# Page groups of the sample attention in pairs: values of the last pair, both score blocks, then a dense quarter ahead of each of two turns

## What was changed

Groups 4 to 27 run as twelve pairs. The page buffers, the arithmetic and the fetch lists stay. The groups 28 to 31 stay single, but turn 27 is now ahead of scores 28. In the first four groups values 0 come after scores 3, and turn 3 ahead of values 2. ScalarE and VectorE have their lists reordered to match.

```diff
         def pe_s(pe):
-            for n in range(STEPS_S + 2):
+            pe_scores(pe, 1)
+            pe_own_turns(pe)
+            pe_turn(pe, 0)
+            pe_scores(pe, 2)
+            pe_turn(pe, 1)
+            pe_scores(pe, 3)
+            pe.wait_ge(ylo_ready, KT)
+            pe_values(pe, 0)
+            pe_values(pe, 1)
+            pe_gate1(pe, 0, 3)
+            pe_turn(pe, 2)
+            pe_own_values(pe)
+            pe_turn(pe, 3)
+            for j in PAIRED:
+                n = 2 * j
                 b, c = divmod(n, CHUNKS)
-                if 0 < n < STEPS_S:
-                    pe_scores(pe, n)
...
+                pe_values(pe, n - 2)
+                pe_values(pe, n - 1)
+                pe_scores(pe, n)
+                pe_scores(pe, n + 1)
+                if c == 2:
                     pe_out(pe, b - 1)
...
+                pe_gate1(pe, b, c)
+                pe_turn(pe, n)
+                pe_gate1(pe, b, c + 1)
+                pe_turn(pe, n + 1)
+            for n in ALONE:
+                pe_scores(pe, n)
+                pe_values(pe, n - 2)
+                if n == STEPS_S - 1:
+                    pe_out(pe, NB - 2)
+                if n > ALONE[0]:
                     pe_turn(pe, n - 1)
...
         def act_s(act):
...
+            for j in PAIRED:
+                n = 2 * j
                 b, c = divmod(n, CHUNKS)
-                if c == 0 and b:
+                if c == 0:
                     act_factor(act, b - 1)
...
+                act_exp(act, n)
+                act_exp(act, n + 1)
+                if c == 2:
                     act_y_s(act, b - 1)
...
+                act_turned_s(act, n)
+                act_turned_s(act, n + 1)
+                if c == 2:
+                    act_gate1(act, b)
...
         def dve_s(dve):
...
+            for j in PAIRED:
+                n = 2 * j
                 b, c = divmod(n, CHUNKS)
-                if 0 < n < STEPS_S:
-                    dve_scores(dve, n)
...
+                dve_scores(dve, n)
+                dve_scores(dve, n + 1)
+                if c == 0:
                     dve_factor(dve, link, b - 1)
-                if c == 1 and b:
                     dve_join(dve, link, b - 1)
-                if c == 3 and b:
+                else:
                     dve_y_s(dve, b - 1)
-                if c == 3:
                     dve_rank(dve, link, b)
```

More of the change, by code:

```diff
@@ L1778, in pe_gate1 @@
             pe_dense(pe, slot(n_gate1, i), xn_hi, xn_lo, part=(part * 2, part * 2 + 2))
+        PAIRED = range(2, (NB - 1) * CHUNKS // 2)
+        ALONE = range((NB - 1) * CHUNKS, STEPS_S)
         def pe_s(pe):
-            for n in range(STEPS_S + 2):
-                b, c = divmod(n, CHUNKS)
-                if 0 < n < STEPS_S:
-                    pe_scores(pe, n)
[L1785 to L1789, removed]
-                    pe_out(pe, b - 1)
[L1791 to L1797, removed]
-                    pe_turn(pe, n - 1)
[L1799 to L1802, removed]
+            pe_scores(pe, 1)
[13 more added lines that the diff above has]
+                n = 2 * j
+                b, c = divmod(n, CHUNKS)
+                pe_values(pe, n - 2)
[3 more added lines that the diff above has]
+                if c == 2:
+                    pe_out(pe, b - 1)
+                pe_gate1(pe, b, c)
[8 more added lines that the diff above has]
+                if n > ALONE[0]:
+                    pe_turn(pe, n - 1)
+            pe_gate1(pe, NB - 1, 0)
+            pe_turn(pe, STEPS_S - 1)
+            pe_values(pe, STEPS_S - 2)
+            pe_gate1(pe, NB - 1, 1)
+            pe_values(pe, STEPS_S - 1)
             pe_gate1(pe, NB - 1, 2)
@@ L1853, in act_s @@
             act.activation(own[:], own[:], ACT.Exp).then_inc(own_exp, 1)
-            for n in range(STEPS_S + 1):
+            act_exp(act, 0)
+            act_exp(act, 1)
+            act.wait_ge(own_t, 1)
+            act.activation(pt_own[:].rearrange("p i r -> p (i r)"), own_turn, ACT.Copy).then_inc(own_tc, 1)
+            act_turned_s(act, 0)
+            act_exp(act, 2)
+            act_turned_s(act, 1)
+            act_exp(act, 3)
+            act_turned_s(act, 2)
+            act.wait_ge(own_pv, 1)
+            act.activation(own_out[:], dps[:, spare, :, 0:NB // 2 * 64], ACT.Copy).then_inc(own_done, 1)
+            act_turned_s(act, 3)
+            act_gate1(act, 0)
+            for j in PAIRED:
+                n = 2 * j
                 b, c = divmod(n, CHUNKS)
-                if c == 0 and b:
+                if c == 0:
                     act_factor(act, b - 1)
-                if c == 3 and b:
+                act_exp(act, n)
+                act_exp(act, n + 1)
+                if c == 2:
                     act_y_s(act, b - 1)
[L1860 to L1865, removed]
-                    act_turned_s(act, n - 1)
[L1867 to L1871, removed]
+                act_turned_s(act, n)
+                act_turned_s(act, n + 1)
+                if c == 2:
+                    act_gate1(act, b)
+            act_factor(act, NB - 2)
+            for n in ALONE:
+                if n == STEPS_S - 1:
+                    act_y_s(act, NB - 2)
+                act_exp(act, n)
+                if n > ALONE[0]:
+                    act_turned_s(act, n - 1)
+            act_factor(act, NB - 1)
+            act_turned_s(act, STEPS_S - 1)
             act_y_s(act, NB - 1)
@@ L1933, in dve_s @@
             link = chains["dve"]
-            for n in range(STEPS_S + 2):
-                b, c = divmod(n, CHUNKS)
-                if 0 < n < STEPS_S:
-                    dve_scores(dve, n)
[L1938 to L1941, removed]
+            dve_scores(dve, 1)
+            dve_scores(dve, 2)
+            dve.wait_ge(own_exp, 1)
+            link(dve.tensor_reduce(ssum[:, :, 8], own[:], AX, ALU.add))
+            dve_scores(dve, 3)
+            dve_rank(dve, link, 0)
+            for j in PAIRED:
+                n = 2 * j
+                b, c = divmod(n, CHUNKS)
+                dve_scores(dve, n)
+                dve_scores(dve, n + 1)
+                if c == 0:
                     dve_factor(dve, link, b - 1)
-                if c == 1 and b:
                     dve_join(dve, link, b - 1)
-                if c == 3 and b:
+                else:
                     dve_y_s(dve, b - 1)
-                if c == 3:
                     dve_rank(dve, link, b)
+            for n in ALONE:
+                dve_scores(dve, n)
+                if n == ALONE[0]:
+                    dve_factor(dve, link, NB - 2)
+                if n == ALONE[1]:
+                    dve_join(dve, link, NB - 2)
+                if n == STEPS_S - 1:
+                    dve_y_s(dve, NB - 2)
+                    dve_rank(dve, link, NB - 1)
+            dve_factor(dve, link, NB - 1)
+            dve_join(dve, link, NB - 1)
             dve_y_s(dve, NB - 1)
```

## The program it belongs to

```python
    def body(inp):
        qb, kb, vb, pt = inp
        k_past = cache_k[layer, pt].reshape(past, KV_HEADS, hd)
...
        gate = jnp.einsum("grtd,ngd->grtn", qh.astype(jnp.float32).reshape(KV_HEADS, GQA_REP, t, hd), k_mean).reshape(h, t, n_full)
        _, sel = lax.top_k(gate, topk)
...
        return _moba_core(qh, k_sel, v_sel, sel_ok, k_own, v_own, own_ok)
...
    merged = (gs[:, :, 0] * (y_ssd @ lw["w_ssd_out"]) + gs[:, :, 1] * (y_att @ lw["w_attn_out"])
              + gs[:, :, 2] * (y_mem @ lw["w_mem_out"]))
```

## Where the time went without the edit

| what | value |
|---|---|
| time, median of 3 | 1735.63 us |
| the profiled execution, and its span | 1731.93 us, 1730.2 us |
| the stage of the page groups | about 805 to 932 us of the span |
| busy share of TensorE, whole span | 97% |
| TensorE busy in 836 to 896 us | 12.00 us of every 12 us |
| granted clock in these stretches | 1.00 |
| DMA engines' busy share in them, and rate | 0.84 to 0.96, 287 to 321 GB/s |
| the highest rate of a 12 us stretch (812 to 824) | 372 GB/s at 0.99 |
| one page (256 KB), issue to landing | 2.7 / 4.2 / 6.5 us (least, median, most) |
| split of a weight tile on GpSimd (from 880.71 us) | 1.04 us, then 2.81 us |
| one score matmul | 0.59 to 0.64 us, four of them 1.08 us |

### Its profile

The page is one execution under the profiler, slowest core; times in us unless marked ns, Lnnn a source line. Parts: engine busy times, 40 slices in busy tenths (PEclk is TensorE's granted clock), DMA queues, the critical chain, the costliest instruction groups (busy, mean ns, idle before and its releaser), DMA issues.

```text
span 1730.2 us, 35163 instructions
## 1 busy us (share of the span) xinstructions
PE 1677.5 (97%) x13633; PEld 1547.5 (89%) x13633; DVE 1050.6 (61%) x1811; ACT 664.6 (38%) x1845; POOL 819.2 (47%) x923
## 2 busy tenths in 40 slices
PE   7999999999999999999999999999999999999997
PEld 7888888899988999776777998889999999999997
DVE  7787788722885324777655632222347997788564
ACT  5466556613564101566442113321124441443231
POOL 6655455555554566222454543336674135115335
PEclk9999999999999999999999999999999999999998
DMA  4212331323223223114995365522222222321223
GB/s 171 73 62 101 114 107 56 103 80 118 89 74 113 99 85 122 38 49 151 315 305 196 121 228 199 206 106 86 77 83 93 81 85 74 110 69 67 98 74 113
DMA packets 53740, 198.53 MB, mean 115 GB/s; under 512 B 6353, under 2 KB 7378, under 8 KB 50002
## 3 DMA queue, kind: packets, MB, share of 16 engines
q1 hardware_dynamic: 42050, 134.84, 23.5%
q10 hardware_dynamic: 7056, 46.85, 7.2%
q0 software_dynamic: 4480, 14.68, 2.6%
HBM read 180.43 MB, written 15.92 MB: 113 GB/s over the span
## 4 chain that ended last, share of the span: by engine, by line
PE 69%; DVE 19%; ACT 6%; issue 3%; DMA 1%; POOL 1%; POOLq 0%; DVEq 0%; SPq 0%; ACTq 0%
PE dps L214 27%; PE dps L219 13%; PE dps L234 10%; DVE cout L938 4%; PE dps L2591 3%; PE dps L2595 2%; PE psLE L1728 1%; DVE fout L2859 1%; DVE fout L2858 1%; DVE nmax L1568 1%; PE psY L1751 1%; ACT cs_rhs L722 1%; ACT bm L749 1%; PE psLE L2182 1%; DVE w_lo L2945 1%
## 5 line engine op out<-in xcount | busy, mean ns | idle before, releaser
L3038 POOL TENSOR_TENSOR w_lo<-w_raw,w_hi 128x256 fp32r<-128x256 f32 x596 | 498.7, 867 | 12.4
L3034 POOL TENSOR_SCALAR w_hi<-w_raw 128x1024 fp32r<-128x1024 f32 x149 | 165.7, 1112 | 548.2 <-PE dps L234 266.2
L214 PE MATMUL dps<-xn_hi,w_hi 128*128 128x288 f32 x1504 | 326.0, 298 | 0.0
L214 PE MATMUL dps<-xn_lo,w_hi 128*128 128x288 f32 x1504 | 319.6, 294 | 0.0
L214 PEld LDWEIGHTS dps<-xn_lo,w_hi 128*128 128x128 f32 x1504 | 244.4, 189 | 0.0
L214 PEld LDWEIGHTS dps<-xn_hi,w_hi 128*128 128x128 f32 x1504 | 241.5, 188 | 1.7 <-issue 0.2
L219 PE MATMUL dps<-xn_hi,w_lo 128*128 128x288 f32 x1504 | 215.6, 296 | 0.0
L219 PEld LDWEIGHTS dps<-xn_hi,w_lo 128*128 128x128 f32 x1504 | 205.8, 189 | 0.0
L234 PE MATMUL dps<-xn_hi,w_hi 128*128 128x288 f32 x624 | 142.7, 310 | 4.0 <-DVE xn_lo L376 3.1
L234 PE MATMUL dps<-xn_hi,w_lo 128*128 128x288 f32 x624 | 134.0, 296 | 0.0
L234 PE MATMUL dps<-xn_lo,w_hi 128*128 128x288 f32 x624 | 133.6, 296 | 0.0
(11 more groups left out here) (468 smaller groups left out, 3255.3 us busy)
## 6 DMA issues: line engine op xcount, KB each, us to landing
w_raw<-wstream_dram SPq DMA_DIRECT2D x209, 512.0 KB, 3.5
pages<-kv_pages_dram SPq DMA_DIRECT2D x72, 256.0 KB, 4.4
pages<-kv_pages_dram POOLq DMA_DIRECT2D x56, 256.0 KB, 4.0
st_in<-state_t_dram ACTq DMA_DIRECT2D x8, 1024.0 KB, 5.1
ssm_s_dram<-st_in ACTq DMA_DIRECT2D x8, 1024.0 KB, 4.2
kc<-mem_kt_dram ACTq DMA_DIRECT2D x4, 2048.0 KB, 8.8
vc<-mem_v_dram ACTq DMA_DIRECT2D x3, 2048.0 KB, 9.6
w_more<-wstream_dram SPq DMA_DIRECT2D x8, 512.0 KB, 4.4
```

Source lines behind the costliest of these rows:

```text
L214: pe.matmul(dps[:, par, b, 0:cw], w_hi[:, par, k * P:(k + 1) * P], a[:, k, c0:c0 + cw], start=(k == 0 and j == 0), stop=False)
L3034: pool.tensor_scalar(w_hi[:, par, :], w_raw[:, par, :], 1.0, 1.0, ALU.mult, ALU.mult).then_inc(w_hi_done, 1)
L3038: ins = pool.tensor_tensor(w_lo[:, par, at], w_raw[:, par, at], w_hi[:, par, at].bitcast(F32), ALU.subtract)
```

## Measured

New time over old: 1.004, so close to no change.

The changed kernel took 1742.18 us (median of 8 runs, 1737.43 to 1744.16), the kernel before beside it 1735.09 us (8 runs, 1731.5 to 1736.21). The ratio is 1.004, interval 1.003 to 1.005: about 7 us slower. The two profiled executions took 1743.86 and 1731.93 us.

What follows compares the result with a forecast made beforehand. TensorE, busy without a gap, was taken to bound the kernel where the change acts. The terms, -5 + 3 + 1 + 1 to 3 us, came to about zero: 1735.3 us, with 1730 to 1741.5 us 8 times in 10.

Steps and rivals of the forecast that it cites:

- Values 0 behind scores 3: In the first four groups, values 0 moved after scores 3 were to cost about 0.5 us.
- Fewer width changes: On TensorE, three changes of weight width a pair instead of six, some 0.14 us each: 5 us saved over twelve pairs.
- The second values wait for their copy: In each pair TensorE waits for the copy before the second values: 0.2 to 0.3 us a pair, 3 us in all.
- The odd fetch behind a weight split: Once a sequence GpSimd's 3.9 us split leaves about 5.5 us for a 6.0 us fetch: 0.5 us, six times, partly hidden.
- Turn 27 ahead of the last four groups: At the end of the stage, turn 27 ahead of the latency-bound last four groups was to cost about 0.5 us.
- The range's slow end: Page fetches, in bursts, come 1 to 1.5 us late in each sequence on top of the waits: 1741 us.

## Looking back

### Why the prediction was wrong

The forecast was no change, 1735.3 us; the kernel got 7 us slower (ratio 1.004, 1.003 to 1.005), just above the range. The main cause of the measured outcome is that the pages of the odd groups, which GpSimd fetches, land too late in the new order: TensorE waited 9.0 us for pages where it had waited 1.5, and 4.24 us of it in one place, in front of the scores of group 5 at the entry of the stage, with 1.4 us of slow clock behind. With the entry alone put back the kernel took 1737.7 us (ratio 1.0026, 1.0011 to 1.0042), and with that and GpSimd's weight split put behind the page fetch 1736.0 us (1.0005, 0.9995 to 1.0014), against 1742.2 us paired and about 1735 us before. So the two together account for the loss.

- **Values 0 behind scores 3 cost about 0.5 us: this is the step that failed.** The prediction gave this move 0.5 us without a row for it and did not follow the buffer that values 0 free. The fetch of group 5 waits for values 0. It started 2.8 us later in the stage, together with the fetch of group 6 and with a weight tile behind that, where before it had a lead of 1.9 us. It took 9.8 us to the scores instead of 8.5 us, and the new order wants scores 5 right behind scores 4. The result is the wait of 4.24 us, and after that idle time the granted clock was 0.61 and 0.54 for 4 us, which cost 1.4 us more. The entry took 28.7 us, before 22.2: 6.5 us where the prediction had 0.5. Of these, 5.1 us are page waits (5.33 us instead of 0.28) and 1.4 us the clock. The kernel before with values 0 alone moved behind scores 3, and no pair in it, took 1739.2 us (ratio 1.0019, 1.0007 to 1.0031; 4.3 us above the kernel before) and lost 6.3 us in the entry of its profiled execution, the slowest of its ten. With the fetch of group 6 held back in the paired kernel, fetch 5 took 6.0 us, but the wait went on to group 7 (2.39 us) and later groups, and the time stayed at 1743.0 us.
- **Fewer width changes save 5 us: right in size.** The prediction put a change between weights 128, 64 and 32 columns wide at 0.14 us, three saved a pair, 0.42 us. The trace has 0.15 us less for two score blocks, 0.13 for two value blocks where no copy holds them (1.03 us for both at the entry, where two single ones take 1.16), and 0.14 to 0.18 for the turn in the middle: 0.42 to 0.46. The Trainium skill says in "TensorEngine Tiling (Array Packing)", section "Key Properties", that changing the tiling mode drains TensorE; the trace agrees. No run changed the width alone.
- **The second values wait for their copy, 0.2 to 0.3 us a pair: right.** Two value blocks start to end take 1.34 us in a pair against 1.03 without the wait, 0.31 us. Together with the saving on width changes a pair takes 7.47 us instead of 7.62.
- **The odd fetch behind a weight split, about 6 us needed and 5.5 there, 1 to 3 us in all: right in sum, in part right in cause.** In the paired kernel the scores of groups 11, 15, 23 and 27, each behind such a fetch, waited 2.2 us in sum (for group 11 the fetch needed 6.85 us and had 6.2); a second execution of it had 0.6 to 0.9 us at all five such places, 3.7 us in sum. They eat what the pairs gain: eleven pairs took 86.25 us, the same work before 85.92. With the entry put back, moving the split behind the fetch took these waits from 3.8 us to 2.5, not to nothing.
- **Turn 27 ahead of the last four groups costs 0.5 us: right in number only.** The end took 20.82 us against 20.31, but in the trace the difference is page waits, 1.40 us instead of 0.82. With the split behind the fetch the end took 20.1 to 20.2 us with turn 27 in the same place.
- **The range's slow end** had the fetches late in each sequence by 1 to 1.5 us. They were late by 0.3 to 1.0 us there, and by 4.24 us once, at the entry.

What stays open is how the loss divides. With the weight split moved behind the fetch and the late entry left in, the kernel took 1737.7 us, 4.6 us less than the paired one beside it, though its profiled execution still waited 3.54 us at group 5. With the entry already put back the same move gave only 1.8 us. The runs with the late entry left in spread from 1733 to 1745 us, so the wait at the entry is perhaps not there, or not with the slow clock, in each execution; that was not shown, as only one execution of each kernel has a trace.

### What to carry to other kernels

When a reordering delays the work that frees a buffer, follow that buffer: when its fetch starts now, what else is on the DMA engines at that moment, and when its data are wanted in the new order. The steady loop can be right to a tenth of a us and the entry still decide, since there the buffers are all being filled at once and the DMA engines are full. A fetch issued by an engine that also computes starts when that engine is free, not only when the buffer is: behind the weight split the fetch of group 7 started at 825.11 us, 6.3 us after that of group 5, and with the split moved behind it 4.5 us after (821.67 - 817.14). Putting the issue ahead of the computing was worth 1.8 to 4.6 us here, but look at which fetch stands behind the computing then.

### What the runs showed that was not expected

- An idle wait of a few us costs more than itself: after 4.24 us without a matmul the granted clock was near its lower level for 4 us, and scores to turn took 4.15 us instead of 2.71. In the single order with values 0 late, idle times of 1.34 and 2.18 us at scores 3 and 5 were each followed by 4 us at 0.50 to 0.67; in the kernel with entry put back and split moved, 1.56 us at scores 3 was not. With fetch 6 held, 1.46 us at scores 3 was not and 2.39 us at scores 7 was.
- Taking a competitor away from a late fetch made it 3.8 us faster (9.8 to 6.0 us) and the kernel no faster: the wait went to the fetch behind.
